# Queries mirrored to match the bias as it lands, and the fills of the gated linear attention dealt out between decays and heads

### Which function is being tuned?

```python
# layer 0, mixer_ab: sparse attention (three branches, gated) and sliding-window attention, both with a
# relative bias that depends on (query - key) alone; layer 1, mixer_cd: grouped attention with the same bias
s = q @ k.T * scale + bias[rel_bucket(query_pos - key_pos)]      # masked where the key lies ahead
y = softmax(s) @ v                                               # per head; gates = sigmoid(h @ w_gates)

# layers 2 and 3, hybrid_mixer, gated linear attention of four heads:
log_alpha = log_sigmoid(g_low @ gate_up + b_gate) / 16
b = cumsum(log_alpha)                                            # the decays
o = ((q * exp(b)) @ (k * exp(-b)).T, causal) @ v                 # the heads, in chunks
out = concat(rmsnorm(attention), rmsnorm(o) * silu(gr)) @ w_out
```

### What does the change do?

Four things change. The reversal of the bias goes, with its eight matmuls and eight copies, and the bias is used as it lands. Query rows are stored backward within each block of 128 when they are copied from the bank, and the outputs of attention are read backward when they are copied out after their transposition. The gates of the first mixer, which are laid out by rows, are turned round by two matmuls of 24 columns, from which ScalarE takes its exponential. In the hybrid mixers the twelve steps of `fill1()` go to steps 0, 2, 4, 6, 8, 10 and 11 of `decays()` and to the five steps of `linear()`, and the rotation products of one tile come half a tile later.

```diff
+DECAY_FILL = (0, 2, 4, 6, 8, 10, 11)
...
+        def blocks(ap):
+            return ap.rearrange("p (b t) -> p b t", b=2)
+
+        def backwards(ap):
+
+            return blocks(ap)[:, :, ::-1]
...
+        def now_and_then(fill, steps):
+
+            for n in itertools.count():
+                if n in steps:
+                    next(fill, None)
+                yield
...
                     if rope is not None and last >= 5:
-                        q.wait_ge(s_take, TAKEN[m, "T", last])
-                        for j, p in enumerate(parts):
-                            n = n0 + t + j
-                            if n >= 5:
-                                mm(p[2], rot, hy.QP[n % 2]).then_inc(s_rot, 1)
-                        rel[b] = [(s_rr, 8 * rope + last - 4)]
+                        half_turns(m, rope, b, range(max(5, n0 + t), last + 1), n0 + t)
+
+            def half_turns(m, layer, b, ns, n0):
+                q.wait_ge(s_take, TAKEN[m, "T", ns[-1]])
+                for n in ns:
+                    o = 256 * (n - n0)
+                    mm(banks[b][:, o:o + 256], rot, hy.QP[n % 2]).then_inc(s_rot, 1)
+                rel[b] = [(s_rr, 8 * layer + ns[-1] - 4)]
...
                       proj_M(0, AB_M[:1], 0, (2, 3)))
-                q.wait_ge(s_b, 16)
-                for j in range(8):
-                    claim(j % 4)
-                    dst = BIAS[:, 2 * j:2 * j + 2, :]
-                    e.matmul(banks[j % 4][:, :], rev, dst, start=True, stop=True).then_inc(s_rv, 1)
-                    rel[j % 4] = [(s_rvd, j + 1)]
+                def gates():
+                    claim(3)
+                    for qt in range(2):
+                        t = mm(banks[3][:, 32 * qt:32 * qt + 24], rev, ab.VM[:, qt, 384:408])
+                    t.then_inc(s_gr, 1)
+                    rel[3] = [(s_gt, 2)]
...
                 def fill():
                     yield from proj_T(0, AB_T[AB_PRE:AB_Q], AB_PRE, (2, 3))
                     yield from proj_M(0, AB_M[1:], 1, (3,))
+                    gates()
                     yield
                     yield from compress()
...
                 def fill1():
                     yield from proj_M(m, HY_M[:2], 0, (2, 3))
-                    yield from proj_T(m, HY_T[HY_PRE:HY_PRE + 2], HY_PRE, (2, 3), rope=layer)
-                    yield from proj_M(m, HY_M[2:5], 2, (2, 3))
+                    yield from proj_T(m, HY_T[HY_PRE:HY_PRE + 2], HY_PRE, (2,))
+                    last = proj_M(m, HY_M[2:5], 2, (3, 2))
+                    yield next(last)
+                    half_turns(m, layer, 2, (HY_PRE, HY_PRE + 1), HY_PRE)
+                    yield from last
...
                 f = fill1()
-                weave(decays(), f)
+                weave(decays(), now_and_then(f, DECAY_FILL))
                 weave(linear(), f)
...
                     if scale_of is None:
-                        t = copy(HH[:, c, :], src)
+                        t = copy(blocks(HH[:, c, :]), backwards(src))
                     else:
                         t = copy(HH[:, c, :], src, scale=scale_of(c))
...
                     if n < 8:
-                        return copy(ab.QA[:, n - 4, :], o, scale=0.125)
+                        return copy(blocks(ab.QA[:, n - 4, :]), backwards(o), scale=0.125)
                     if n == 8:
                         return copy(ab.K[:, 2, :], o)
-                    return copy(ab.QB[:, n - 9, :], o, scale=0.125)
+                    return copy(blocks(ab.QB[:, n - 9, :]), backwards(o), scale=0.125)
...
                 def gates():
-                    q.wait_ge(s_take, TAKEN[0, "M", 1, 1])
+                    q.wait_ge(s_gr, 1)
                     for qt in range(2):
-                        e.activation(ab.GT[:, qt, :], ab.VM[:, qt, 384:408], ACT.Exp, scale=-1.0).then_inc(s_gt, 1)
+                        e.activation(ab.GT[:, qt, :], banks[3][:, 32 * qt:32 * qt + 24], ACT.Exp,
+                                     scale=-1.0).then_inc(s_gt, 1)
...
                     if n < 5:
-                        return copy(cd.QC[:, n - 1, :], o, scale=0.125)
+                        return copy(blocks(cd.QC[:, n - 1, :]), backwards(o), scale=0.125)
...
                 def fill1():
                     yield from proj_M(HY_M[:2], 0, take_m, (2, 3))
-                    yield from proj_T(HY_T[HY_PRE:HY_PRE + 2], HY_PRE, take, (2, 3))
-                    yield from proj_M(HY_M[2:5], 2, take_m, (2, 3))
+                    yield from proj_T(HY_T[HY_PRE:HY_PRE + 2], HY_PRE, take, (2,))
+                    yield from proj_M(HY_M[2:5], 2, take_m, (3, 2))
...
                     if scale_of is None:
-                        t = tt(HL[:, c, :], src, HH[:, c, :].bitcast(F), ALU.subtract)
+                        t = tt(blocks(HL[:, c, :]), backwards(src), blocks(HH[:, c, :].bitcast(F)), ALU.subtract)
                     else:
                         t = stt(HL[:, c, :], src, scale_of(c), HH[:, c, :].bitcast(F), ALU.mult, ALU.subtract)
...
                         if m < 2:
-                            q.wait_ge(s_rvd, 8)
+                            q.wait_ge(s_b, 16)
...
-                for j in range(8):
-                    q.wait_ge(s_rv, j + 1)
-                    e.tensor_copy(BIAS[:, 2 * j:2 * j + 2, :].rearrange("p a b -> p (a b)"),
-                                  banks[j % 4][:, :]).then_inc(s_rvd, 1)
...
+                    q.wait_ge(s_b, 16)
                     e.tensor_copy(ab.BC[:, 0, :, 0:7], BIAS[:, 0:8, 159:256:16]).then_inc(s_dve, 1)
...
                 def fill1():
                     yield from proj_M(HY_M[:2])
-                    yield from proj_T(HY_T[HY_PRE:HY_PRE + 2], HY_PRE, (2, 3), rope=layer)
-                    yield from proj_M(HY_M[2:5])
+                    yield from proj_T(HY_T[HY_PRE:HY_PRE + 2], HY_PRE, (2,))
+                    last = proj_M(HY_M[2:5])
+                    yield next(last)
+                    for j in range(2):
+                        roped(HY_PRE + j, layer, banks[2][:, 256 * j:256 * j + 256], HY_PRE + 1)
+                    yield from last
...
-    v[31:, V_ROW] = 1.0
+    v[:97, V_ROW] = 1.0
```

More of the change, by code:

```diff
@@ L1 @@
+import itertools
 import math
@@ L269, in build @@
         s_look = sem("bias_rows")
-        s_rv = sem("bias_turned")
+        s_gr = sem("gates_turned")
         s_sc = sem("scores")
@@ L317, in build @@
         s_uc = sem("bias_rows_read")
-        s_rvd = sem("bias_ready")
         s_modrd = sem("mod_read")
```

### What does the profiler show before the change?

How to read it: one execution, slowest core, us unless ns; L and a number is a source line. 1 busy time by engine, 2 the same in 40 slices (tenths; PEclk the granted TensorE clock), 3 DMA queues, 4 the chain that set the end, 5 groups by cost and what they waited for, 6 DMA issues and landing times.

```text
span 1504.0 us, 25197 instructions
## 1 busy us (share of the span) xinstructions
PE 1381.9 (92%) x10624; PEld 1314.1 (87%) x10624; DVE 965.9 (64%) x1638; ACT 658.3 (44%) x1062; POOL 23.1 (2%) x48
## 2 busy tenths in 40 slices
PE   2899799999989999999998989999999998999996
PEld 0788698999978888999988879899998877899996
DVE  5667967886577667666466376666556556566654
ACT  1334344444444545444444354444444444454442
POOL 0000000000000000000000000000000000000000
PEclk9878699999999999999999899999999989999998
DMA  9836436767646552544534223454553322255451
GB/s 385 288 111 257 179 112 223 282 238 255 202 154 219 214 204 85 193 172 153 204 127 148 100 85 113 141 189 160 174 199 137 127 84 86 111 181 184 153 191 50
DMA packets 41197, 258.26 MB, mean 172 GB/s; under 512 B 4587, under 2 KB 6795, under 8 KB 16508
## 3 DMA queue, kind: packets, MB, share of 16 engines
q1 hardware_dynamic: 34320, 211.53, 39.8%
q0 software_dynamic: 5856, 42.21, 7.6%
q10 hardware_dynamic: 908, 2.91, 0.5%
HBM read 255.29 MB, written 1.08 MB: 170 GB/s over the span
## 4 chain that ended last, share of the span: by engine, by line
PE 74%; DVE 13%; ACT 7%; issue 3%; DMA 2%; DVEq 0%; ACTq 0%
PE bank L557 21%; PE bank L559 21%; PE bank L558 21%; PE bank L562 9%; DVE t L1486 7%; ACT t L1056 3%; DVE t L1516 3%; DVE t L1489 2%; DMA t<-wall 1%; PE bank L779 1%; ACT t L1065 1%; DVE t L1748 1%; DMA t<-crow 1%; PE bank L749 1%; ACT t L1189 1%
## 5 line engine op out<-in xcount | busy, mean ns | idle before, releaser
L557 PE MATMUL bank<-t 128*128 128x256 f32 (+1 forms) x3056 | 878.4, 287 | 28.7 <-DVE t L1486 15.2
L559 PE MATMUL bank<-t 128*128 128x256 f32 (+1 forms) x3056 | 867.1, 284 | 0.0
L558 PE MATMUL bank<-t 128*128 128x256 f32 (+1 forms) x3056 | 865.6, 283 | 0.0
L1486 DVE TENSOR_TENSOR t<-t 128x256 f32<-128x256 f32 (+7 forms) x583 | 579.6, 1007 | 233.8 <-ACT t L1056 183.5
L557 PEld LDWEIGHTS bank<-t 128*128 128x128 f32 x3056 | 581.9, 190 | 39.9 <-issue 24.3
L558 PEld LDWEIGHTS bank<-t 128*128 128x128 f32 x3056 | 582.3, 191 | 1.3
L559 PEld LDWEIGHTS bank<-t 128*128 128x128 f32 x3056 | 581.6, 190 | 0.3
L1056 ACT ACTIVATE t<-t 128x2048 fp32r<-128x2048 f32 (+3 forms) x213 | 364.4, 1713 | 51.4 <-PE bank L559 46.5
L562 PE MATMUL bank<-t 128*128 128x256 f32 (+9 forms) x1238 | 241.5, 366 | 66.6 <-DMA t<-consts 24.4
L562 PEld LDWEIGHTS bank<-t 128*128 128x128 f32 (+4 forms) x1238 | 178.1, 209 | 102.7 <-issue 27.9
L1486 DVE TENSOR_TENSOR t<-bank,t 128x256 f32<-128x256 f32 (+6 forms) x234 | 101.4, 442 | 135.1 <-PE bank L559 97.2
(11 more groups left out here) (81 smaller groups left out, 270.0 us busy)
## 6 DMA issues: line engine op xcount, KB each, us to landing
t<-wall SPq DMA_DIRECT2D x150, 1024.0 KB, 4.8
t<-wall SPq DMA_DIRECT2D x64, 704.0 KB, 4.1
t<-wall POOLq DMA_DIRECT2D x40, 1024.0 KB, 5.8
t<-wall SPq DMA_DIRECT2D x6, 512.0 KB, 3.7
t<-scratch SPq DMA_DIRECT2D x1, 2048.0 KB, 10.4
t<-wall SPq DMA_DIRECT2D x2, 576.0 KB, 3.9
t<-xin ACTq DMA_DIRECT2D x1, 1024.0 KB, 9.6
out<-t SPq DMA_DIRECT2D x1, 1024.0 KB, 3.9
```

Source lines behind the costliest of these rows:

```text
L557: e.matmul(out, lh, rh, start=first, stop=False, skip_group_check=True)
L558: e.matmul(out, lh, rl, start=False, stop=False, skip_group_check=True)
L559: return e.matmul(out, ll, rh, start=False, stop=last, skip_group_check=True)
L1486: return e.tensor_tensor(out, a, b, op)
```

### How long did it take before?

| | before |
|---|---|
| median of three runs | 1511.91 us |
| profiled execution, its own time | 1505.76 us |
| its span | 1504.0 us |
| TensorE busy | 1381.9 us (92%) |
| VectorE busy | 965.9 us (64%) |
| ScalarE busy | 658.3 us (44%) |
| mean granted clock | 0.956 |
| chain that ended last | TensorE 74%, VectorE 13%, ScalarE 7% |

### What did the forecast say?

TensorE was taken to bound the kernel, 1381.9 of 1504.0 us busy. From 1511.9 us, 6.6 us for the first mixer and 8 us for the two linear stages came off, giving 1497 us, range 1486 to 1506.

### Did it help?

Change in run time: -1.2%.

The changed kernel takes 1490.95 us, the median of four runs (1486.42 to 1492.21), against 1509.04 us of the kernel before (1505.12 to 1512.33): the ratio is 0.9876, with a 95% interval of 0.9839 to 0.9912. The profiled execution's span fell from 1504.0 to 1484.7 us, by 19.3 us.

The account below looks back on a forecast made before the run.

Parts of the forecast that it names:

- Both signs: First mixer and the two linear stages: each was to get faster, by 6.6 us and 8 us.
- the second term: Two linear stages: each ends some 3 to 6 us earlier, 8 us in sum, later rotation included.
- The reversal: First mixer: turning the bias falls away, 7.0 us; gate matmuls add 0.4 us, mirrored reads nothing; net 6.6 us.
- The linear stages: Hybrid mixers: five fills among the heads, 2.9 us each, cover a head's copies; about 10 us were exposed before.
- The way to the other side: Linear stages: decays' chain doesn't shorten, TensorE idles over 12 us, each ends 6 us later; 1517 us; slower: 0.04.

### Why was the prediction right, and for which wrong reason?

**The sum.** The forecast was 1497 us (1486 to 1506) and faster; the measured time is 1490.95 us. Two terms made it: 6.6 us from dropping the reversal of the bias and 8 us from the two linear stages, 14.6 us from a kernel before at 1511.9 us; measured were 18.1 us from 1509.04 us. Both signs hold and both stages are where the time went, but the second term's cause was named wrongly.

**The reversal.** The step was that the 7.0 us in which TensorE and VectorE turned the bias round fall away whole, with 0.4 us for turning the gates. With the mirroring alone the kernel took 1502.25 us against 1509.21, 7.0 us less, and in its trace TensorE gains 6.5 us at that place; the gate matmuls take 0.5 us. The mirrored reads, priced at nothing without a row for it, cost nothing (421 and 420 ns for the same subtraction forward and backward). This step was right.

**The linear stages: the step that failed.** The change did two things there: it moved five of the twelve fills (half projection tiles, 24 matmuls each) from the decays to among the heads, and it put the rotation products of one tile, four matmuls of the rotary embedding, half a tile later. The prediction took the gain for that of the five fills, covering the copies between a head's two products, and put the later rotation in as an aside ("included"). It is the other way round. The main cause of the gain in the linear stages is the later rotation: with the mirroring in place, this alone took the time from 1502.25 to 1489.34 us, 12.9 us, and the fills dealt out on top of it left it where it was (1490.95). The fills dealt out without the later rotation gave 1499.5 us, 2.8 us less than the mirroring alone, which the intervals can't tell from nothing.

**How the rotation gains.** Before, TensorE stopped twice for it in each hybrid mixer: in the first, 2.28 us ahead of the rotation products (for ScalarE's copy, which stood behind the decays in its queue) and 2.09 us behind them, until the next tile could take the bank (which VectorE was still reading), both from start to start; the idle times are 1.90 and 1.71 us. From the second wait on the granted clock was low for 6.8 us. Nine idle products put in both waits left the detour about as long as it was (5.84 against 5.64 us) and kept the clock at 1.00. From the last projection matmul ahead of the waits to the 49th behind it took 13.7 and 14.5 us in the two hybrid mixers with the rotation early, 11.6 and 12.0 us with the idle products, and 8.8 us in both with the rotation late. So 2.1 and 2.5 us of the later rotation's gain there are clock, and 2.8 and 3.2 us the waits themselves. Another 2.0 and 2.5 us lie at the heads, which come behind a shorter wait: in the first hybrid mixer the wait fell from 3.28 to 2.25 us and the heads' 66 records from 11.52 to 10.60 us. Together these are near the 6.4 and 7.5 us that the profiles show for the two mixers over the mirroring alone; 2.6 us of the second is that one profile's low clock (it read so much slower than the kernel before with the same instructions). The edit also sends the next tile to the other bank, and what the order gives and what the bank gives wasn't separated.

Of the clock the Trainium skill (TensorE: Matmul & The Clock Gate, "What's actually happening") says that it is set by how busy TensorE has been recently. The pair of kernels with and without idle products agrees: 0.66 against 1.00 behind the same detour.

**Why dealing out the fills gives nothing on top.** The prediction missed the price. At the heads it pays: their 66 small records take 7.2 us of TensorE in pieces, against a 2.25 us wait and 10.60 us in one piece with all fills in the decays, some 5.7 us. In the decays it costs as much: TensorE runs ahead, waits 2.69 us at the rotation and 1.85 us for the first masks where the other kernel waits 1.13 us, and the next fill behind each wait takes 4.3 and 5.1 us by its starts, where a fill takes 2.8 us at the full clock. That is 3.4 us of waits and 3.8 us of clock, 7.2 us in all, a little more than it gains.

**Where the second term was lucky.** The prediction did see that TensorE would run out of fills and that some of the work would run at the low clock. It put the first masks at 833 to 836 us on the clock of the kernel before, a wait of 10 us or more, and 17 us for the four fills and the heads behind them. The masks came at 831 (821.0, and TensorE had been 9.9 us ahead on entering the stage), with waits of 2.69 and 1.85 us, and the fills and heads took 20.6 us. The two errors offset each other: the stage ended 5.5 us earlier, within the 3 to 6 us forecast. The seven fills in the decays pay only with the other five among the heads: with the heads bare the kernel took 1504.8 us, 13.9 us more than the changed one, with a wait of 10.07 us and all four heads at a clock of 0.50.

**What the profiled spans add.** The profile after shows 3.8 us in the second mixer, which no term had. With the mirroring alone that stage lost 0.6 us, with all fills in the decays it stood at 0.0 and with the rotation early and the fills dealt out it lost 2.9 us, all with the same instructions there. It is where low-clock stretches fall in one execution, not an effect of the change: they add up to 13.7 us there in the kernel before, 3.4 us in the changed kernel and 20.5 us in the one that lost 2.9 us.

**The way to the other side.** Named was a chain of decays that doesn't shorten, with TensorE idle over 12 us in each linear stage, at 1517 us. It did shorten. The nearest to it is the kernel with bare heads, idle for 10.07 us, and even that came to 1504.8 us.

### What carries over to other kernels?

When a product needs a copy of its predecessor's result from an engine that also works off a long chain, put half a tile of independent matmuls before it, and send the next tile to another bank than the one it writes; here the two together gave 12.9 us, more than the rest of the change. Before fills are moved from one stage to another, price the stage they leave as carefully as the one they enter. When a change has two parts in one stage, don't read the gain off the part that is easier to see: only a kernel with one of them tells.

### What did the runs show of the hardware that was not expected?

Two waits of 1.90 and 1.71 us with four products between them were followed by a low-clock stretch (clock 0.66 over the next 7 us), which cost the fills behind 2.1 to 2.5 us. Nine unread 256-column float32 products in the waits prevented it in both hybrid mixers.

Low-clock stretches come and go between executions where TensorE's work is the same: from 451.3 to 454.7 us the clock was 0.50 in one profile (19 matmul records), and for the same work in another 1.00 (29 records). Against the kernel before, the second mixer and its feed-forward layers stood between 3.8 us faster and 2.9 us slower in six profiled kernels that have the same instructions there. So a gain of 2 to 4 us in one stage, read from two profiles, isn't yet a gain.
